# Rotary position products with the halves exchanged by VectorE between 32-row blocks

### What is the reference?

```python
def apply_rope(x, ang):
    cos = jnp.cos(ang)[None, :, None, :]
    sin = jnp.sin(ang)[None, :, None, :]
    x1, x2 = jnp.split(x.astype(jnp.float32), 2, axis=-1)
    out = jnp.concatenate([x1 * cos - x2 * sin, x1 * sin + x2 * cos], axis=-1)
    return out.astype(x.dtype)

# first layer
    qa = apply_rope(rms_norm(qa.reshape(B, S, A_HEADS, HEAD_DIM), g_qa), ang_2d)
    ka = apply_rope(rms_norm(ka.reshape(B, S, A_KV_HEADS, HEAD_DIM), g_ka), ang_2d)
    ...
    qb = apply_rope(qb.reshape(B, S, B_HEADS, HEAD_DIM), ang_1d)
    kb = apply_rope(kb.reshape(B, S, B_KV_HEADS, HEAD_DIM), ang_1d)
# second layer
    q = (rms_norm(cq, g_cq) @ w_uq).reshape(B, S, C_HEADS, C_NOPE + C_ROPE)
    q_nope, q_rope = jnp.split(q, [C_NOPE], axis=-1)
    q_rope = apply_rope(q_rope, ang_c)
    ...
    k_rope = apply_rope(kr.reshape(B, S, 1, C_ROPE), ang_c)
```

### Which lines change?

The rotation products and their two constant matrices are gone. VectorE makes the sine products in blocks of 32 rows: a product reads one half of a head and writes its rows in the other half's place. The signs move into the sine table. For the latent heads, whose halves are 16 features, the weight columns are laid out so that each half begins a 32-row block, and only the rows from 64 on are turned; ScalarE copies a latent head straight into its place, where VectorE turns it.

```diff
 def mla_tile(nope, rope):
 
-    return np.concatenate([padded(nope, 64), padded(rope, 64)])
+    return np.concatenate([padded(nope, 64), padded(rope[:16], 32), padded(rope[16:], 32)])
...
-CONSTS = [('ident', P), ('ones', P), ('ones64', P), ('rot64', P), ('rot32', P), ('band', 3 * P), ('colmask', GRID),
+CONSTS = [('ident', P), ('ones', P), ('ones64', P), ('band', 3 * P), ('colmask', GRID),
...
-    def rot(lo, hi, half):
-        r = np.zeros((P, P))
-        for q in range(lo, hi):
-            if (q - lo) % (2 * half) < half:
-                r[q + half, q] = -1.0
-            else:
-                r[q - half, q] = 1.0
-        return r
-    z['rot64'] = rot(0, 128, 32)
-    z['rot32'] = rot(64, 96, 16)
...
     rep = lambda a: np.concatenate([a, a, a, a], axis=1).T
-    rows = lambda f, fill: np.concatenate([np.full((64, S), fill), np.concatenate([f(lat), f(lat)], 1).T,
-                                           np.full((32, S), fill)])
-    ropes = np.stack([rep(np.cos(two)), rep(np.sin(two)), rep(np.cos(one)), rep(np.sin(one)),
-                      rows(np.cos, 1.0), rows(np.sin, 0.0)]).astype(np.float32)
+    turn = lambda a: np.concatenate([a, -a, a, -a], axis=1).T
+    pad = lambda n, fill: np.full((n, S), fill)
+    rows = lambda f, fill, sign: np.concatenate([pad(64, fill), sign * f(lat).T, pad(16, fill), f(lat).T, pad(16, fill)])
+    ropes = np.stack([rep(np.cos(two)), turn(np.sin(two)), rep(np.cos(one)), turn(np.sin(one)),
+                      rows(np.cos, 1.0, 1), -rows(np.sin, 0.0, -1)]).astype(np.float32)
...
+    def swapped_product(self, dve, src, sin, dst, rows):
+
+        for r in range(rows, P, 64):
+            a, b = slice(r, r + 32), slice(r + 32, r + 64)
+            dve.tensor_tensor(dst[a, :], src[b, :], sin[b, :], ALU.mult).then_inc(*self.s['vec'].up())
+            dve.tensor_tensor(dst[b, :], src[a, :], sin[a, :], ALU.mult).then_inc(*self.s['vec'].up())
+
...
-                def rotate(m):
-                    pe.wait_ge(*(s['normed'].at(m + 1) if m < heads else raw_ready(m)))
-                    if m >= 2:
-                        pe.wait_ge(*s['mixed'].at(m - 1))
-                    pe.matmul(ps[:, 4 + m % 2, :], self.c('rot64'), base(m), start=True, stop=True).then_inc(*s['rotated'].up())
-
...
-                    if m >= 2:
-                        rotate(m - 2)
...
-                    if e in (2, 5):
-                        rotate(n - 2 + e // 3)
...
                     _, r, dst = tiles[m]
-                    dve.wait_ge(*s['rotated'].at(m + 1))
+                    if m >= heads:
+                        dve.wait_ge(*raw_ready(m))
                     if m:
                         dve.wait_ge(*s['mixed'].at(m))
                     else:
                         dve.wait_ge(*s['ropes_in'].at(64))
                     dve.tensor_tensor(t1[:, :], base(m), rope[:, r, :], ALU.mult).then_inc(*s['vec'].up())
-                    dve.tensor_tensor(t2[:, :], ps[:, 4 + m % 2, :], rope[:, r + 1, :], ALU.mult).then_inc(*s['vec'].up())
+                    self.swapped_product(dve, base(m), rope[:, r + 1, :], t2, 0)
                     dve.wait_ge(*s['vec'].now())
                     dve.tensor_tensor(dst, t1[:, :], t2[:, :], ALU.add).then_inc(*s['mixed'].up())
...
-                first = 5 * P
+                first = 3 * P
...
-        h, raw = p('h_c', [P, DT, S], 95), p('raw_c', [P, 3, S], 111)
+        h = p('h_c', [P, DT, S], 95)
...
-                        pe.wait_ge(*s['l_out'].at(4))
-                        pe.matmul(ps[:, 5, :], self.c('rot32'), kraw[:, :], start=True, stop=True).then_inc(*s['kr_rot'].up())
-
-                def rotate(i):
-                    pe.wait_ge(*s['c_raw'].at(i + 1))
-                    if i >= 2:
-                        pe.wait_ge(*s['c_mix'].at(i - 1))
-                    pe.matmul(ps[:, 3 + i % 2, :], self.c('rot32'), raw[:, i % 3, :], start=True, stop=True).then_inc(*s['c_rot'].up())
                 for i in range(8):
                     if i == 0:
                         pe.wait_ge(*s['c_norm'].at(3))
-                        pe.wait_ge(*s['kr_done'].at(1))
                     if i >= 2:
                         pe.wait_ge(*s['c_raw'].at(i - 1))
                     self.contract(pe, ps[:, 5 + i % 2, :], low_t[0:2], s['c_q'])
-                    if i:
-                        rotate(i - 1)
...
-                rotate(7)
-                pe.wait_ge(*s['c_mix'].at(7))
                 pe.wait_ge(*s['c_raw'].at(8))
                 pe.wait_ge(*s['c_kout'].at(8))
                 self.contract_tokens(pe, [ps[:, b, :] for b in (3, 5, 6, 7)], [[low[:, 2, t * P:(t + 1) * P] for t in range(4)]], 4, s['c_v'])
                 pe.wait_ge(*s['l_copy'].at(8))
-                pe.wait_ge(*s['c_mix'].at(8))
...
                     act.wait_ge(*s['c_q'].at(i + 1))
-                    if i >= 3:
-                        act.wait_ge(*s['c_mix'].at(i - 2))
-                    act.activation(raw[:, i % 3, :], ps[:, 5 + i % 2, :], ACT.Copy).then_inc(*s['c_raw'].up())
+                    act.activation(q[:, i, :], ps[:, 5 + i % 2, :], ACT.Copy).then_inc(*s['c_raw'].up())
...
-                def turned(base, rotated, dst, signal):
-                    dve.tensor_tensor(t1[:, :], base, rope[:, 0, :], ALU.mult).then_inc(*s['vec'].up())
-                    dve.tensor_tensor(t2[:, :], rotated, rope[:, 1, :], ALU.mult).then_inc(*s['vec'].up())
+                turned = slice(64, P)
+                dve.wait_ge(*s['rope_in'].at(32))
+                dve.tensor_tensor(kr[:, :], kraw[:, :], rope[:, 0, :], ALU.mult).then_inc(*s['vec'].up())
+                self.swapped_product(dve, kraw, rope[:, 1, :], t2, 64)
+                dve.wait_ge(*s['vec'].now())
+                dve.tensor_tensor(kr[turned, :], kr[turned, :], t2[turned, :], ALU.add).then_inc(*s['kr_done'].up())
+
+                def finish(i):
+                    dve.wait_ge(*s['c_raw'].at(i + 1))
+                    dve.wait_ge(*(s['c_mix'].at(i) if i else s['kr_done'].at(1)))
+                    dve.tensor_tensor(t1[turned, :], q[turned, i, :], rope[turned, 0, :], ALU.mult).then_inc(*s['vec'].up())
+                    self.swapped_product(dve, q[:, i, :], rope[:, 1, :], t2, 64)
                     dve.wait_ge(*s['vec'].now())
-                    dve.tensor_tensor(dst, t1[:, :], t2[:, :], ALU.add).then_inc(*signal.up())
-                dve.wait_ge(*s['rope_in'].at(32))
-                dve.wait_ge(*s['kr_rot'].at(1))
-                turned(kraw[:, :], ps[:, 5, :], kr[:, :], s['kr_done'])
-
-                def finish(i):
-                    dve.wait_ge(*s['c_rot'].at(i + 1))
-                    dve.wait_ge(*(s['c_mix'].at(i) if i else s['kr_done'].at(1)))
-                    turned(raw[:, i % 3, :], ps[:, 3 + i % 2, :], q[:, i, :], s['c_mix'])
+                    dve.tensor_tensor(q[turned, i, :], t1[turned, :], t2[turned, :], ALU.add).then_inc(*s['c_mix'].up())
```

### Where does the old version spend its time?

How to read it: one execution, slowest core, us unless ns; L and a number is a source line. 1 busy time by engine, 2 the same in 40 slices (tenths; PEclk the granted TensorE clock), 3 DMA queues, 4 the chain that set the end, 5 groups by cost and what they waited for, 6 DMA issues and landing times. The chain is left out here.

```text
span 3052.1 us, 34848 instructions
## 1 busy us (share of the span) xinstructions
PE 2945.1 (96%) x14152; PEld 1916.8 (63%) x14152; DVE 1502.9 (49%) x3053; ACT 614.0 (20%) x1289; POOL 0.3 (0%) x5
## 2 busy tenths in 40 slices
PE   8989999999999999999999999999999999999997
PEld 3545488888544454888885445466654544688886
DVE  4652454453326534566646973444441203566653
ACT  3450310100115503100000021422220102222200
POOL 0000000000000000000000000000000000000000
PEclk9999999999999999999999999999999999999999
DMA  4012122222220222222221111211112231222222
GB/s 141 28 41 84 62 83 83 96 91 97 76 69 31 66 90 76 83 83 83 83 97 62 56 56 56 69 43 36 43 43 85 94 97 55 76 83 89 91 83 76
DMA packets 61936, 224.30 MB, mean 73 GB/s; under 512 B 6992, under 2 KB 7120, under 8 KB 61264
## 3 DMA queue, kind: packets, MB, share of 16 engines
q1 hardware_dynamic: 61776, 222.07, 21.8%
HBM read 219.95 MB, written 2.10 MB: 73 GB/s over the span
## 5 line engine op out<-in xcount | busy, mean ns | idle before, releaser
L935 PE MATMUL ps<-h,ring 128*128 128x512 f32 x784 | 357.0, 602 | 2.5 <-PEq L2801 2.5
L935 PEld LDWEIGHTS ps<-h,ring 128*128 128x128 f32 x784 | 144.4, 191 | 169.3 <-issue 164.8
L1383 PE MATMUL ps<-h,ring 128*128 128x256 f32 x1008 | 240.5, 382 | 6.1 <-DVE u L1405 4.6
L1383 PE MATMUL ps<-h_sums,w_sums 128*128 128x256 f32 x1008 | 224.4, 379 | 0.0
L1383 PEld LDWEIGHTS ps<-h,ring 128*128 128x128 f32 x1008 | 192.2, 191 | 35.5 <-DVE u L1405 5.7
L923 PE MATMUL ps<-h,ring 128*128 128x512 f32 x480 | 208.4, 592 | 0.0
L1383 PEld LDWEIGHTS ps<-h_sums,w_sums 128*128 128x128 f32 x1008 | 191.8, 190 | 25.8
L923 PEld LDWEIGHTS ps<-h,ring 128*128 128x128 f32 x480 | 91.3, 190 | 112.6 <-issue 111.1
L981 DVE TENSOR_TENSOR x<-x,ps 128x512 f32<-128x512 f32 x48 | 33.0, 688 | 226.4 <-PE ps L923 226.4
L599 PE MATMUL ps<-hid_sums,d_sums 128*128 128x256 f32 x528 | 121.8, 379 | 0.0
L923 PE MATMUL ps<-o_x,ring 128*128 128x512 f32 x256 | 110.6, 593 | 3.7 <-PEq L1130 3.7
(11 more groups left out here) (547 smaller groups left out, 4563.2 us busy)
## 6 DMA issues: line engine op xcount, KB each, us to landing
ring<-stream_dram SPq DMA_DIRECT2D x395, 512.0 KB, 3.6
bias<-bias_dram SPq DMA_DIRECT2D x8, 448.0 KB, 4.9
mem<-mem_dram SPq DMA_DIRECT2D x3, 1024.0 KB, 5.1
x<-x_dram SPq DMA_DIRECT2D x4, 512.0 KB, 7.4
out_dram<-x SPq DMA_DIRECT2D x8, 256.0 KB, 2.2
rope_ab<-ropes_dram SPq DMA_DIRECT2D x4, 256.0 KB, 9.1
s_big<-s_big_dram SPq DMA_DIRECT2D x1, 1024.0 KB, 4.9
constants<-constants_dram SPq DMA_DIRECT2D x1, 768.0 KB, 12.1
```

The lines of the kernel that those rows point to most:

```text
L935: mm = pe.matmul(out, w, r, start=(k == 0), stop=(k == len(rhs) - 1))
L1383: mm = pe.matmul(ps[:, bank + at, 0:256], w(k), x(k), start=start and k == 0, stop=k == 3, skip_group_check=not start)
```

### How long did it take before?

| | |
|---|---|
| device time, median of 3 | 3054.28 us |
| the profiled execution's own time | 3054.26 us |
| its span, first to last instruction | 3052.1 us |
| TensorE (PE) busy | 2945.1 us, 96% of the span |
| VectorE (DVE) busy | 1502.9 us, 49% |
| ScalarE (ACT) busy | 614.0 us, 20% |
| mean granted TensorE clock | 0.994 of full speed |
| DMA | 224.30 MB, 73 GB/s over the span |

### Did it help?

New time over old: 0.9961, so close to no change.

The changed kernel takes 3042.69 us (median of 5 runs, 3041.60 to 3045.18) beside 3055.36 us for the kernel before; the ratio is 0.9961, with a 95% interval from 0.9946 to 0.9976. The 12.7 us between the medians are less than the 16.3 us forecast, and 3042.69 us lies above the stated range.

The account below looks back on a forecast made before the run. TensorE was taken to set the pace in both stages, with VectorE keeping up. Removing 19 rotations x 0.86 = 16.3 us, all on the path, with nothing added for VectorE, gave 3038.0 us, range 3034.5 to 3041.0.

Parts of the forecast that it names:

- 16.3 us forecast: First and latent stage: 10 and 9 rotations leave TensorE, 19 x 0.86 = 16.3 us, all on the path.
- the stated range: Whole kernel: 3034.5 to 3041.0 us around the predicted 3038.0 us.
- Each rotation holds TensorE for 0.86 us, and 19 of them are on the path.: TensorE, both stages: ten rotations in the first, nine in the latent, each 0.86 us, go from the path.
- VectorE needs 6.7 us for a normalised tile, TensorE 7.7, so VectorE keeps up.: First stage: VectorE's work per normalised tile, 6.7 us, fits within TensorE's 18 passes of 0.43, 7.7 us.
- The waits that are new release nothing later than before.: New waits are for copies that TensorE had to wait for already, so nothing is released later.
- A 32-row product follows its predecessor in 0.60 us.: VectorE's sine products: 32 rows cost what 128 do, about 0.60 us from one start to the next.
- Slower, if a product into another block took four times as long.: First stage, ten tiles: four times 0.69 us, some 60 us more on VectorE, kernel about 3110 us; chance of slower 0.02.
- Put at nothing: the attention behind the first stage.: Attention after the first stage: the prediction names no gain or cost for it.

### Why the prediction missed: a loop between ScalarE and VectorE

The main cause: in the first stage ScalarE and VectorE wait for each other in a loop through the three buffers of the unnormalised copies, and the three added 32-row products lengthen that loop to 10.13 us for a normalised tile, against 7.7 us that TensorE needs. TensorE then paused for 0.33 and 2.78 us and ran at half its clock behind the second pause, which cost 1.81 us more. With a fourth buffer and the same instructions on every engine, both pauses were gone and the kernel took 3037.04 us instead of 3042.69, 17.9 us less than the 3054.95 of the kernel before beside it; the attention behind the stage started at 99.38 us instead of 104.68, and 0.4 us of these 5.3 were gained ahead of the first rotary tile. With three buffers and one sine product over 128 rows in the place of the four (the exchange left out) it took 3037.52 us. The direction of the forecast came out; its size did not, as it put nothing for this loop.

- *Each rotation holds TensorE for 0.86 us, and 19 of them are on the path.* Right. The latent stage gave its nine: the change made in that stage alone moved the attention behind it from 925.03 to 917.41 us. The first stage holds 9.1 us, ten rotations and 0.5 us that TensorE had lost in waiting for VectorE before the first of them. It gave 4.17 us; the other 4.9 are the three losses above.
- *VectorE needs 6.7 us for a normalised tile, TensorE 7.7, so VectorE keeps up.* This is the step that failed. The sum was one of work, and VectorE does have the time: with four buffers it did a tile in 7.1 us and kept up. But with three buffers its tile isn't free to start. ScalarE's square and copy of tile m wait for the sum of tile m-3, then come the roots (3.0 us in all), then VectorE's root, scaling, products and sum (7.1 us). What had to be compared with TensorE's 7.7 us was the loop, 3.0 + 7.1 = 10.1 us. The kernel before had the same waits; with one sine product they make a loop of 7.9 us (measured in the changed kernel with that product), less than TensorE's 8.58 us for a tile with its rotation. There ScalarE's square waited for TensorE and not for VectorE, as its timeline before the change shows:

```profile
51.39 0.60 ACT L1665 ACTIVATE sq_ab<-ps 128x512 f32<-128x512 f32 x1 [5.68 <-PE ps L923]
```

- *The waits that are new release nothing later than before.* Wrong for the same reason. The new waits were harmless; an old one, ScalarE's wait for VectorE's sum, released the copy later, because the sum came 2.25 us later (6.42 us behind the tile's first root instruction on VectorE, 4.17 before).
- *A 32-row product follows its predecessor in 0.60 us.* Mis-sized: 0.71 to 0.72 us. With a single 128-row product in place the next start came after 0.60 us. This adds 0.5 us to the loop, the three products themselves the rest. The Trainium skill, page "VectorE: DVE Perf Modes", section "Two Vector instructions with no wait between them", has a model by which an instruction whose input or output starts in another group of 32 partitions than the last read or the last write of that memory did is held until all earlier VectorE instructions have finished. The trace agrees: a record lasts 0.68 to 0.69 us, and the swapped products start after that end, the in-place product 0.08 us ahead of it.
- *Slower, if a product into another block took four times as long.* It did not: each record lasts 0.68 to 0.69 us, as those over 128 rows do. The price named for it, some 60 us more on VectorE, was summed too low: four products with 2.07 us more each, over ten tiles, are 83 us. The forecast does not rest on it.
- *Put at nothing: the attention behind the first stage.* It took 96.88 us instead of 95.71, 1.2 us more, at a lower granted clock near its start. It was as long with the fourth buffer (96.82 us), so the loop is not its cause; the cause is open.

The Trainium skill, page "Perfetto Trace Analysis", section "Optimization Strategy", says that the same gap repeating on the engine that should be saturated can mean too little buffer space for the next tile. The trace agrees in part: a fourth buffer did end the loss, but the repeating gaps stood on the two helper engines, 7.23 us on ScalarE and up to 3.01 us on VectorE, and on TensorE only two pauses showed.

What stays open: the first stage gave 4.17 us, the attention behind it took back 1.2, the latent stage gave 7.7; together 10.7 us, as the start of the attention behind the latent stage shows (925.03 to 914.30 us). The medians differ by 12.7 us. Behind the latent stage the shift between the two traces wanders between 10.6 and 12.3 us, as stretches at a lower clock fall differently in each execution (from 1360 to 1385 us the granted clock was 0.86 before and 0.93 after); these are not traced to the change. All four kernels with the new latent stage (the changed one, that with a fourth buffer, that with one sine product, that with the old first stage) gain 1.6 to 2.0 us on the one trace of the kernel before over its stretch from 1185 to 1811 us. The changed kernel's trace, its slowest execution at 3045.18 us, loses 1.7 us again between 1937 and 2350 us, which the three others don't.

### What carries over to other kernels?

Before moving work onto an engine that looks idle, follow the waits in a circle: add up everything between a buffer's release and the next release of it, over all engines, and compare that loop, divided by the number of tiles it spans, with the bottleneck's time for a tile. A loop that was hidden by a little (7.9 against 8.58 us here) comes out when it gets longer and when the bottleneck gets faster, and this change did both; the faster bottleneck alone (a loop of 7.88 against 7.7 us) made no pause here. One more buffer gave back 4.9 us of the stage for 256 KB of SBUF (128 x 512 elements of 4 bytes): by the program's waits the same 10.1 us then span two tiles, 5.1 us for each.

### What did the runs show that was not expected?

In the changed kernel's first stage a pause of 2.8 us on TensorE cost 1.8 us more afterwards: the granted clock was 0.55 from 74.5 to 78 us (0.50 from 76 to 78 us), where it had been 1.00. The Trainium skill, page "TensorE: Matmul & The Clock Gate", section "What's actually happening", gives the two levels as 1.2 GHz for an idle and 2.4 GHz for a busy array; the trace agrees, with 0.50 and 1.00 of full speed granted.

The first attention behind the stage is 0.9 to 1.2 us longer in all three kernels without rotations in the first stage: 96.88 us in the changed kernel, 96.82 with a fourth buffer and 96.58 with one sine product, against 95.71 before. Its opening pauses of 0.8 and 2.2 us are the same, but the granted clock falls behind them. The same 4.5 us of the attention's opening, first in the kernel before, then in the changed one:

```profile
108.50:113.00 4.50, 1.99 (x8) 0.78 (x8) 2.86 (x7) 1.45 (x5) 0.00 (x0) 1.00 0.00 0
```

```profile
104.20:108.70 4.50, 1.99 (x8) 0.77 (x8) 2.96 (x7) 1.32 (x4) 0.00 (x0) 1.00 0.00 0
108.50:113.00 4.50, 4.12 (x14) 2.30 (x16) 3.26 (x11) 2.02 (x7) 0.00 (x0) 0.62 0.00 0
```

Up to its second group of products the attention runs alike; then the changed kernel has 0.62 of the clock for 4.5 us, where the kernel before keeps 1.00 (from 110 to 125 us). The kernel with rotations in its first stage, changed in the latent stage alone, kept 1.00 there too, and its attention took 95.71 us. What decides it stays open.
